# A decoder layer: sample rows projected in column groups, small loads moved ahead, and the second normalisation woven in by thirds

### Which function is being tuned?

```python
mod = jax.nn.silu(c) @ w_ada + b_ada
xn = rms_norm(x, norm1_g) * (1 + sc1) + sh1
qa, ka, va, qb, kb, vb, iq, ik, iw = split_proj(xn @ w_in)      # 2888 columns
...                                    # attention A (windows) and B (indexer, top 256 keys)
o = jnp.concatenate([oa, ob], axis=-1)
x = x + g1 * (o @ w_out)
xn = rms_norm(x, norm2_g) * (1 + sc2) + sh2
gate, up = jnp.split(xn @ w_gate_up, 2, axis=-1)                # 2 x 2816 columns
return x + g2 * ((jax.nn.silu(gate) * up) @ w_down)
```

### What was edited?

Sample rows: for chunks 4 to 11 the ninth unit is no longer 24 matmuls. Eight float32 matmuls with 32 stationary columns, one per 128 input features, run in four column groups of TensorE at unit 4 of the chunk before, from the unsplit weights. ScalarE copies the four partial sums out, and one float32 matmul with a selection matrix adds them in the ninth unit. Small loads: `expand`, `pick` and `headsel` are loaded at the head of the prompt's attention, and the first three key windows ahead of the mask. Second normalisation: each third is started as soon as its part of the last output tile is there, and the first gate and up block takes both high-weight passes of both sides before the passes with the low activations.

```diff
+            def sample_rows(n):
+                c = proj_no[n]
+                pe.wait_ge(raw_in[n % 3], 16 * (n // 3 + 1))
+                pe.wait_ge(pads, 2)
+                for k in range(KD):
+                    j = 32 * (k % 4)
+                    mm = pe.matmul(bank[3][j:j + NSAMP, WCH:2 * WCH], xsamp[:, k, :], raw[:, n % 3, k, :],
+                                   start=(k < 4), stop=(k >= 4))
+                mm.then_inc(sx_mm, 1)
...
                     dst = unit_bank(u)[:, 0:w]
+                    if t == NTILE and c >= 4:
+                        pe.wait_ge(sx_relu, 2 + min(c - 2, len(proj) - 4))
+                        pe.matmul(dst[0:NSAMP, :], rowsel[:], samp[:, c % 2, :], start=True, stop=True).then_inc(unit_mm, 1)
+                        if c == len(proj) - 1:
+                            turn_first_head(t - FIRST_TURN_AT)
+                        continue
...
+                    if t == SAMPLE_AT and 3 <= c < len(proj) - 1:
+                        sample_rows(n + 3)
...
+                        if t == SAMPLE_AT + 1 and c < len(proj) - 1:
+                            act.wait_ge(sx_mm, 2 + c - 2)
+                            act.activation(samp[:, (c + 1) % 2, :], bank[3][:, WCH:2 * WCH],
+                                           ACT.Copy).then_inc(sx_relu, 1)
...
-            sp.dma_start(pages[:], A["page_table"].rearrange("n p -> (n p)").unsqueeze(0)).then_inc(pages_in, 16)
+            sp.dma_start(pages[:], A["page_table"].rearrange("n p -> (n p)").unsqueeze(0)).then_inc(small_in, 16)
+            for dst, src in ((expand[:], A["expand"]), (pick[:], A["pick"]), (headsel[:], A["headsel"])):
+                sp.dma_start(dst, src).then_inc(small_in, 16)
...
-            for dst, src in ((expand[:], A["expand"]), (mask[:, 0:2, :], A["mask_as"]), (pick[:], A["pick"]),
-                             (headsel[:], A["headsel"])):
-                sp.dma_start(dst, src).then_inc(ldc, 16)
-            for n in range(NSEQ):
+            for n in range(3):
+                load_window(n)
+            sp.dma_start(mask[:, 0:2, :], A["mask_as"]).then_inc(ldc, 16)
+            for n in range(3, NSEQ):
                 load_window(n)
...
-                    if u == 3 * KD - 2:
-                        sums(False)
-            sums(True)
+                    if u >= 3 * KD - 2:
+                        sums(u - 3 * KD + 2)
...
+                    passes = [(side, p) for side in range(2) for p in range(3)]
+                    if first:
+                        passes = [(0, 0), (0, 1), (1, 0), (1, 1), (0, 2), (1, 2)]
...
+                    if first and th == 0:
+                        sums(2)
...
+            square(KD - 1, 0)
+            square(KD - 1, 1)
+            root(0)
+            normed_high(0, range(0, 4))
+            square(KD - 1, 2)
+            normed_high(0, range(4, KD))
+            root(1)
+            normed_high(1, range(KD))
+            root(2)
+            hidden(0, 0, True, thirds=(0,))
+            split_gate_up(0, 1, True)
+            act.wait_ge(xn_s, 3)
+            act.activation(ahi[:, :, SEQ:TOK], xn[:, :, SEQ:TOK], ACT.Copy).then_inc(xn_hi, 1)
+            normed_high(2, range(KD))
...
+            v.wait_ge(x1_done, 3 * KD - 1)
+            inverse_root(0)
+            normed(0, range(0, 3))
+            residual(KD - 1, 2)
+            normed(0, range(3, KD))
+            normed_low(0)
+            inverse_root(1)
+            normed(1, range(KD))
+            hidden(0, 0, True, (0,))
+            normed_low(1)
+            v.wait_ge(x1_done, 3 * KD)
+            inverse_root(2)
```

More of the change, by code:

```diff
@@ L224, in front @@
     pick = T.at("pick", [P, 2, NSAMP], F32, T.end)
+    xsamp = T.at("xsamp", [P, KD, NSAMP], F32, T.end - 1280)
+    T.end += 256
     wsel = T.at("wsel", [P, 2, NSAMP], F32, T.end)
@@ L245, in front @@
     rlS = T.at("rlS", [P, 2, NEWW], F32, T.end)
+    samp = T.at("samp", [P, 2, WCH], F32, T.end - 4 * 2 * NEWW)
+    T.end = UB + 4 * ROWS * WCH + 4 * 2 * NEWW
     LB = T.end
@@ L267, in front @@
     usq = T.at("usq", [P, 4, WCH], BF16, LB + 26624)
+    rowsel = T.at("rowsel", [P, NSAMP], F32, T.end)
     assert T.end <= LB + 28928
@@ L347, in front @@
     SPLIT_AT = 2
+    SAMPLE_AT = 4
     def kind(u):
@@ L462, in front @@
     sx_ev = sem("sx_ev")
-    sx_mm = sem("sx_mm")
-    sx_relu = sem("sx_relu")
+    sx_mm = sem("sample_scores_then_group_rows")
+    sx_relu = sem("sample_relu_then_copied_rows")
     sx_sc = sem("sx_sc")
@@ L648, in project @@
                         ada_turn(turns[t - MOD_TURN_AT])
+                    if t == SAMPLE_AT and 3 <= c < len(proj) - 1:
+                        sample_rows(n + 3)
+                    if t == NTILE and c == 3:
+                        pe.wait_ge(sx_relu, 3)
                     if c == 2 and t in (0, 2):
@@ L958, in load @@
                     act.wait_ge(wlo_done, proj_no[m] + 1)
+                    if proj_no[m] >= 4:
+                        act.wait_ge(sx_mm, 2 + proj_no[m] - 3)
                 src = A["w_ada" if kd == "ada" else "w_in"][0, :, col:col + w].rearrange("(k p) n -> p k n", p=P)
@@ L966, in load_first_head @@
                 act.wait_ge(wlo_done, len(proj))
+                act.wait_ge(sx_mm, 2 + len(proj) - 4)
                 act.wait_ge(ada_mm, len(adas))
@@ L1140, in _ @@
             pool.wait_ge(ix_mm, 48)
+            pool.wait_ge(sx_tr, 3)
+            pool.tensor_tensor(xsamp[:], xhi[:, :, SEQ:TOK].bitcast(F32), xlo[:, :, SEQ:TOK].bitcast(F32),
+                               ALU.add).then_inc(pads, 1)
             for q, n in enumerate(ns):
@@ L1304, in _ @@
                 link(v.tensor_scalar(wsel[:, g, :], pick[:, g, :], wrow[:, g:g + 1], None, ALU.mult))
+            v.wait_ge(ik_out, 32)
+            link(v.tensor_reduce(rowsel[:], ident[:].rearrange("p (j r) -> p r j", j=4), AX.X, ALU.add))
             v.wait_ge(dve, chain[0])
@@ L1516, in attention @@
     assert T.end <= PERS_END
+    headsel = T.at("headsel2", [P, 8], F32, T.end)
+    pick = T.at("pick2", [P, 2, NSAMP], F32, T.end)
+    assert T.end <= PERS_END
+    expand = T.at("expand2", [NSAMP, 2, P], F32, MIXER_A + 12 * 1024)
+    S.update(headsel2=headsel, pick2=pick, expand2=expand)
     ld = sem("s_load")
@@ L1633, in attention @@
     st_copy = sem("st_copy")
-    pages_in = sem("pages_in")
+    small_in = sem("pages_and_selections_in")
+    S.update(small_in=small_in)
     v_hi = sem("v_hi")
@@ L1767, in _ @@
                 if h == 10:
-                    pool.wait_ge(pages_in, 16)
+                    pool.wait_ge(small_in, 64)
                     pool.wait_ge(k_lo, 8)
@@ L2001, in sample_attention @@
     vpg = T.at("vpg", [P, NSEQ, KT, P], F32, T.end)
-    expand = T.at("expand2", [NSAMP, 2, P], F32, T.end)
-    pick = T.at("pick2", [P, 2, NSAMP], F32, T.end)
-    headsel = T.at("headsel2", [P, 8], F32, T.end)
+    expand, pick, headsel, small_in = S["expand2"], S["pick2"], S["headsel2"], S["small_in"]
     mask = T.at("mask_s4", [P, 4, NEWW], F32, T.end)
@@ L2077, in _ @@
                              ).then_inc(ow_in[d], 16)
-        NCONST = 16 * 4
+        NCONST = 16
         @block.gpsimd
@@ L2112, in _ @@
             mm.then_inc(kt, 2)
-            pe.wait_ge(ldc, NCONST)
+            pe.wait_ge(small_in, 64)
             for g in range(2):
@@ L2236, in _ @@
             v.wait_ge(ldc, NCONST)
+            v.wait_ge(small_in, 64)
             v.wait_ge(me, 2)
@@ L2292, in back @@
     SMALL = T.end
-    rstd = T.at("rstd2", [P, TOK], F32, SMALL)
+    rstd = T.at("rstd2", [P, TOK], F32, SMALL + 8 * THIRD)
     otmp = T.at("otmp", [P, 2, NSAMP], F32, T.end)
@@ L2400, in _, with sums @@
         def _(pe):
[L2402 to L2411, removed]
+            def sums(th):
+                pe.wait_ge(sq_sum, 3 * (KD - 3) + th + 1)
+                pe.matmul(pb[4 + th][:, 0:THIRD], ones[:], sqsum[:, th, :], start=True, stop=False)
+                pe.wait_ge(sq_done, 3 * (KD - 1) + th + 1)
+                pe.matmul(pb[4 + th][:, 0:THIRD], ones[:], sq[:, th, :], start=False, stop=True).then_inc(ssq, 1)
             for d in range(KD):
@@ L2439, in gate_up @@
                         pe.wait_ge(h_mul, 3 * f + th - 1)
[L2440 to L2449, removed]
+                    passes = [(side, p) for side in range(2) for p in range(3)]
+                    if first:
+                        passes = [(0, 0), (0, 1), (1, 0), (1, 1), (0, 2), (1, 2)]
+                    for side, p in passes:
+                        a, b = ((gwh, ahi), (gwl, ahi), (gwh, alo))[p]
+                        for k in range(KD):
+                            if first and side == 0 and p == 0:
+                                pe.wait_ge(xn_hi, KD * th + k + 1 + (th == 2))
+                            if first and side == 0 and p == 2 and k == 0:
+                                pe.wait_ge(xn_lo, KD * (th + 1) + (th == 2))
```

(117 more changed lines are left out.)

### Where does the old version spend its time?

One profiled execution on the slowest core, in us unless ns is written; L12 is line 12 of the kernel. 1 busy time (PEld: TensorE's weight loads), 2 busy tenths in 40 slices (PEclk: granted clock), 3 DMA queues, 4 the chain that ended last, 5 costly groups with the idle time before them and its releaser, 6 DMA issues.

```text
span 1742.3 us, 29645 instructions
## 1 busy us (share of the span) xinstructions
PE 1596.6 (92%) x10750; PEld 1502.3 (86%) x10750; DVE 862.1 (49%) x1979; ACT 682.0 (39%) x1780; POOL 601.2 (35%) x757
## 2 busy tenths in 40 slices
PE   4697899999978888886998899999999999999998
PEld 3586699999957777774897799999999999999998
DVE  1804889989957878885215332231330322313305
ACT  4424658888267778773223311102111111021111
POOL 2254157666144324205251423313223233132220
PEclk7799899999989999997999999999999999999999
DMA  7700033535252311007412212111111121111002
GB/s 251 276 25 7 2 121 115 183 109 192 77 158 61 98 37 62 8 1 250 162 35 73 73 37 61 38 35 48 48 48 48 36 60 34 38 48 48 0 1 100
DMA packets 138045, 135.30 MB, mean 78 GB/s; under 512 B 7229, under 2 KB 126957, under 8 KB 137302
## 3 DMA queue, kind: packets, MB, share of 16 engines
q1 hardware_dynamic: 111190, 106.43, 19.4%
q10 hardware_dynamic: 25104, 24.64, 4.3%
q0 software_dynamic: 1648, 2.89, 0.6%
HBM read 115.29 MB, written 27.04 MB: 82 GB/s over the span
## 4 chain that ended last, share of the span: by engine, by line
PE 49%; DVE 2%; ACT 1%; DMA 0%; issue 0%; DVEq 0%; ACTq 0%; SPq 0%
PE bank L2447 29%; PE wide L2463 15%; PE bank L2426 5%; DVE xn L2681 0%; DVE alo L2691 0%; DVE rstd L2665 0%; DMA out_y_p<-yn 0%; ACT ahi L2559 0%; PE bank L2487 0%; ACT gwh L2517 0%; PE wide L2408 0%; DVE yn L2735 0%; ACT L2531 0%; ACT L2549 0%; ACT yn L2583 0%
## 5 line engine op out<-in xcount | busy, mean ns | idle before, releaser
L2702 DVE TENSOR_TENSOR hf<-bank,sg 128x352 f32<-128x352 f32 x66 | 34.6, 525 | 464.0 <-PE bank L2447 454.8
L2604 POOL TENSOR_TENSOR hlo<-hf,hhi 128x352 fp32r<-128x352 f32 x66 | 62.6, 948 | 504.3 <-ACT hhi L2533 504.3
L2447 PE MATMUL bank<-ahi,gwh 128*128 128x352 f32 x1056 | 196.4, 328 | 11.5 <-DVE hf L2702 6.6
L2715 DVE SCALAR_TENSOR_TENSOR x<-wide,modT,x 128x352 f32<-128x352 f32 (+1 forms) x264 | 151.3, 573 | 96.8 <-PE wide L2463 96.8
L2447 PE MATMUL bank<-alo,gwh 128*128 128x352 f32 x1056 | 192.2, 324 | 2.5 <-DVE alo L2691 2.5
L2447 PE MATMUL bank<-ahi,gwl 128*128 128x352 f32 x1056 | 193.1, 325 | 0.0
L2447 PEld LDWEIGHTS bank<-ahi,gwh 128*128 128x128 f32 x1056 | 176.4, 190 | 14.2 <-DVE hf L2702 6.9
L2447 PEld LDWEIGHTS bank<-alo,gwh 128*128 128x128 f32 x1056 | 174.3, 189 | 3.0 <-DVE alo L2691 3.0
L2447 PEld LDWEIGHTS bank<-ahi,gwl 128*128 128x128 f32 x1056 | 175.7, 190 | 0.0
L2463 PE MATMUL wide<-hlo,dwh 128*128 128x352 f32 x528 | 171.3, 325 | 0.0
L2463 PE MATMUL wide<-hhi,dwl 128*128 128x352 f32 x528 | 170.4, 323 | 0.0
(11 more groups left out here) (357 smaller groups left out, 3427.4 us busy)
## 6 DMA issues: line engine op xcount, KB each, us to landing
gw<-in_w_gate_up SPq DMA_DIRECT2D x44, 512.0 KB, 5.0
raw<-in_w_ada ACTq DMA_DIRECT2D x14, 1024.0 KB, 9.0
dw<-in_w_down SPq DMA_DIRECT2D x22, 512.0 KB, 3.6
raw<-in_w_ada SPq DMA_DIRECT2D x10, 1024.0 KB, 7.9
raw<-in_w_in ACTq DMA_DIRECT2D x8, 1024.0 KB, 5.6
scr_x<-xT SPq DMA_DIRECT2D x1, 4224.0 KB, 17.1
xnat<-in_x_prompt SPq DMA_DIRECT2D x8, 512.0 KB, 5.9
scr_q<-ubuf SPq DMA_DIRECT2D x32, 128.0 KB, 3.6
```

The costliest lines, as they stand in the source:

```text
L2447: mm = pe.matmul(pb[2 * s + side][:, 0:THIRD], a[r][:, k, side, :], b[:, k, third(th)], start=(p == 0 and k == 0), stop=(p == 2 and k == K ...
L2604: pool.tensor_tensor(hlo[:, r, third(th)], hf[:, (3 * r + th) % 2, :], hhi[:, r, third(th)].bitcast(F32), ALU.subtract).then_inc(h_lo, 1)
L2702: v.tensor_tensor(hf[:, s, :], pb[2 * s + 1][:, 0:THIRD], sg[:, s, :], ALU.mult).then_inc(h_mul, 1)
L2715: ins = v.scalar_tensor_tensor(out=x1[:, d, cols], in0=src[:, 0:n], scalar=modT[:, 40 + d, 0:1], in1=x1[:, d, cols], op0=ALU.mult, op1=ALU ...
```

### How long did it take before?

| what | value |
|---|---|
| measured, median | 1743.2 us |
| the profiled execution: its time, span | 1743.9 us, 1742.3 us |
| TensorE busy | 1596.6 us, 92% |
| VectorE, ScalarE, GpSimd busy | 862.1, 682.0, 601.2 us |
| 265 to 425 us: TensorE idle | 0 us |
| 425 to 465 us: VectorE busy | 37.92 of 40 us |
| last VectorE and last TensorE work of the projection end | 479.8, 479.9 us |
| sample attention: VectorE's placing ends, first window transposes start | 793.0, 797.07 us |
| first gate and up block starts, second starts | 943.29, 981.79 us |
| one third on VectorE: reciprocal, scaling, low part | 2.35, 4.07, 4.06 us |

### Faster or slower?

The kernel needs nearly the same time, 0.28% less.

The changed kernel takes 1738.5 us, the median of 20 runs (1734.96 to 1741.46), against 1744.0 us for 20 runs of the kernel before: a ratio of 0.9972, 95% interval 0.9965 to 0.9979, so 4.9 us faster by the ratio and 5.5 by the medians. The forecast was 1731.4 us, 11.8 us faster.

The account below looks back on a forecast made before the run. Three stretches, bounded differently: projection by TensorE with VectorE nearly as full, second normalisation serial, sample attention waiting for headsel. Terms 2 + 8.7 + 2.4 - 1.3 = 11.8 us faster, so 1731.4 us, range 1727.5 to 1736.

Parts of the forecast that it names:

- the weave was sized at 8.7 us: Second normalisation, a serial stretch losing 20.6 us: woven, the second gate and up block starts near 973 instead of 981.8.
- a second wrong term: First gate and up block: two of the last third's three passes are already done when its low part comes.
- 1.7 forecast: Second normalisation: the last third's low part is ready near 970 us instead of 971.7.
- the Silu table load: Second normalisation: the middle of the woven stretch gets this load in the way; no separate size given.
- 980.2: First gate and up block before the change: its end in us, from six groups at 3.90 us per 24 matmuls.
- early loads were to save 2.4 us: Sample attention: with headsel resident its 4.80 us wait goes, and transposes start near 794.5 instead of 797.07.
- SyncE's 1.3 us: Head of the prompt's attention: three moved loads cost 0.43 us each, ahead of loads that TensorE waits for.
- 1.1 us of gain: Moved loads together: sample attention shortens by 2.4 us, the prompt's attention grows by 1.3 us.
- 2 us for the sample rows: Input projection: 3.3 us over eight chunks, counted as 2 because VectorE's selection ends with TensorE at 479.8 us.
- the row of 1.93 us: Column-group form of the adaLN chunks, read as eight float32 matmuls, against 2.88 us for a sample unit.
- 0.4 a chunk and 3.3 in all: Input projection: TensorE's saving per chunk after about 0.45 us for selection matmul and switching, and over eight chunks.
- The risk named for a slower kernel: Column groups delay ScalarE's evacuations, VectorE's selection runs 10 us late, weave gives less: near 1748 us; slower had chance 0.01.

### Why was the prediction right in sign and wrong in size?

The direction was right: 11.8 us faster was forecast, 4.9 came (ratio 0.9972). The three parts, each timed alone, add up to the measured change: the weave gave 4.5 us, the sample rows 2.1, and the moved loads cost 1.4 (their interval includes nothing), together 5.2.

**Main cause of the gain.** It is the weave of the second normalisation into the last output tile and the first gate and up block. Alone it brought the kernel to 1739.79 from 1744.1 us (ratio 0.9974). From the end of the output projection's first 552 matmuls (all but its last third) to the first down projection the time fell from 74.7 us to 71.3, and to 70.9 in the full change.

**Step that failed first: the weave was sized at 8.7 us.** It was worth 3.3 to 3.7. The forecast took VectorE's 2.35 us reciprocal, 4.07 us scaling and 4.06 us low part as fixed, wherever they were put. But the woven order puts ScalarE's copy of the second weight tile in the middle of the normalisation, and GpSimd's low split of it follows at once (4.90 us). Before, that split began at 970.1 us, beside the last few of VectorE's low parts only, and it was GpSimd that lost by it: its operation took 5.99 us, where it takes 4.62 alone. Now VectorE's low part of the second third took 8.96 us instead of 4.05, TensorE stood for 6.87 us, and its next 16 matmuls ran at a granted clock of 0.50, that is 1.2 GHz, in 5.06 us instead of 2.75. With GpSimd's split held back until the low parts were done, and nothing else changed, the low part took 4.06 us, the stretch 67.9 us, and the kernel 1735.55 us (ratio 0.9954, 0.9941 to 0.9968). So the two engines' meeting is what kept 3 us of the gain in this stretch. The Trainium skill, "SBUF — State Buffer", section "SBUF: two separate sides", says that VectorE and GpSimd share one pair of ports as an exclusive lock, taken by a VectorE operation in a two-port mode, or with two SBUF inputs where GpSimd's operation reads SBUF too, and held for an instruction. The trace agrees as far as the VectorE operation that met GpSimd's one took 4.82 us and ended at 958.96, next to GpSimd's end at 958.58.

The other 1.9 us of the 8.7 are a second wrong term: the forecast had two of the last third's three passes done when its low part comes, and the second block starting some 3 us later. With GpSimd's split held back, the last low part was ready 1.5 us earlier than before the change, against 1.7 forecast. So the forecast's chain on VectorE was right but for the meeting, and it had room for the Silu table load (1.28 us on ScalarE, for which VectorE idled 3.09 us). But the low passes started 2.3 us after the low part was ready, since TensorE was still at the high passes: it had to wait for ScalarE's high parts one by one, and part of them ran at half clock (2.55 us for eight matmuls instead of 1.46). Also, the first gate and up block ended at 981.79 us before the change and not at 980.2, as the forecast had added up from full-speed matmuls: its first matmuls behind the wait took 2.71 and 1.85 us instead of 1.46.

**Step that failed second: early loads were to save 2.4 us in the sample attention.** The wait for the small load went, as forecast, and the transposes started 6.0 us into the stage instead of 9.2 (in two other traces without the moved loads it was 8.3 and 7.0). The stage stayed at 51.8 us (51.9 before). The forecast stopped at the transposes and did not follow the chain to the next wait: VectorE's first softmax scaling could not run until GpSimd's run of 16 low-part operations had ended, which depends on GpSimd's own 16 page loads and not on the small ones. It took 2.37 us before and 5.09 after and ended 33.7 us into the stage both times; the gain turned into a longer stand. With a pause for GpSimd in that place it took 0.37 us. Even then the block took 51.35 us. TensorE's next work started 4.8 us earlier, but the value windows came late, so that the value matmuls started only 3.0 us earlier, and they ran longer at half clock, as they also did in two kernels without the pause, whose blocks took 54.4 and 54.8 us. Of the three loads at the attention's head, SyncE's 1.3 us are there as forecast (479.48 to 480.78 us), but that they lengthen the attention isn't shown: it takes 303.1 to 304.9 us without them and 304.3 to 305.7 with them. The moved loads alone gave 1745.75 us, 1.4 us slower (interval 0.9999 to 1.0017), so the part came out as a small loss or nothing, not as 1.1 us of gain.

**Step that held by its bound: 2 us for the sample rows.** They gave 2.1 us alone (0.3 to 4.0). The price below it was wrong: the row of 1.93 us was two chunks merged in one line, and eight column-group matmuls take 1.00 us. The selection matmul takes 0.4 to 0.55 us, near its estimate of 0.45. So a sample unit falls from 2.88 us to about 1.5, and eight chunks save some 11 us of TensorE's time. The forecast said 0.4 a chunk and 3.3 in all, where its own terms make 0.5 and 4. It did not matter, because the bound was right: VectorE's search ends the stage. That the amount agrees is luck, as the 2 us were not worked out and came by a way that the forecast did not name. Alone, the sample rows left VectorE's end at 263.07 us after the stage's start (263.02 before), and the stage fell from 266.2 to 264.0 only because the stores behind the last unit came under cover. With four of the search's 31 rounds left out the changed kernel took 1731.43 us, and the stage fell from 265.4 to 256.6 us, with TensorE done 9 us earlier in the stage than before the change.

The risk named for a slower kernel, a search delayed by 10 us, did not come: VectorE ended 264.5 us after the stage's start instead of 263.0 in the full change's trace, and at 263.0 in another.

### What carries over to other kernels?

When work is moved in time, list what GpSimd runs at the new place: a duration read from a row holds only while VectorE's neighbour stays the same, and an operation of VectorE that reads and writes SBUF can last, beside a GpSimd operation, as long as that one does. A wait that goes away is worth nothing until the chain behind it is followed to the next engine that joins, here GpSimd's run. Read the count of a merged row before dividing its time, and where two engines are both nearly full, price a saving on one by the end of the other.

### What did the runs show of the hardware?

- A VectorE operation can miss its turn between two GpSimd operations. The scaling of 128x288 waited through five to six back-to-back GpSimd operations of 0.89 us each (14.24 us for 16) and ended 0.18 us behind the last one. The Trainium skill, "SBUF — State Buffer", section "SBUF: two separate sides", speaks of a lock for the whole instruction; here VectorE was kept out through a whole run of them, and the measurement decides. The same section of the Trainium skill counts operations in a two-port mode among those that take the lock, which can cover a scaling with one tensor input; no run here took that mode away.
- Other pairs took turns. In the projection after the change (timelines of VectorE and GpSimd):

```profile
461.68 2.01 DVE L1466 SCALAR_TENSOR_TENSOR sig<-sig,kp,selE 128x896 f32<-128x896 f32 x1
...
460.90 1.83 POOL L1187 TENSOR_TENSOR qst<-qn,qst 128x512 fp32r<-128x512 f32 x1 [23.69 <-ACT qst L1047]
462.69 3.24 POOL L1190 TENSOR_TENSOR lst<-kn,kst 128x1024 fp32r<-128x1024 f32 x1
```

The VectorE operation took 2.01 us instead of the 1.15 before the change, and ended 0.96 us behind the first of GpSimd's two; the second then took 3.24 us instead of the 2.41 before. VectorE's 128x288 operations that take one input from PSUM kept their 0.45 us in the middle of the run of 16. And it goes both ways: GpSimd's split of the first down tile, beside VectorE's low parts of the last third, took 4.69 us, and 2.42 for the next tile. What decides who waits for one operation and who for a run was not tested.
- The granted clock can hide a gain. The value matmuls of the sample attention took 8.8 to 9.0 us in four traces, 9.7 in one, and 11.4 to 11.9 in three, where half clock (0.50, that is 1.2 GHz) lasted longer. One of the three is the kernel with the pause, which started them 3.0 us earlier in the stage.
- Where the half-clock stretch falls differs from trace to trace: the 552 matmuls ahead of the output projection's last third took 90.79 to 90.81 us before and after, and 91.89 to 92.03 in three of the experiments. The normalisation was compared from the end of those matmuls for this reason.
